# First loads of activations and weights in two unequal steps in place of four equal ones, in a decoder layer on eight cores

### What does this kernel compute?

```python
def rmsnorm(x, g):
    xf = x.astype(jnp.float32)
    inv = lax.rsqrt(jnp.mean(xf * xf, axis=-1, keepdims=True) + EPS)
    return (xf * inv).astype(x.dtype) * g

def layer(x, ...):
    h = rmsnorm(x, g_mix)              # D_MODEL = 1024, 8 groups of 128 rows
    z = h @ w_in
    u, q, k, v, gl = jnp.split(z, SPLITS, axis=-1)
    a = pool_mix(u, ...)
    o, k_state, v_state = attend(q, k, v, sinks)
    ga, gb = jnp.split(jax.nn.sigmoid(gl), 2, axis=-1)
    x = x + (ga * (a @ w_branch_pool) + gb * (o @ w_branch_attn)) @ w_out
    f, conv_state = conv_ffn(x, ...)   # D_FF = 2816
    return x + f, ...
```

### Which lines change?

The eight loads of row groups 0 to 7 and pair 0 (by two groups and four tiles) become four: groups 0 and 1 with tiles 0 to 3, then groups 2 to 7 with tiles 4 to 15. The order in the queue stays activations, weights, activations, weights, and the bytes are the same. TensorE, ScalarE and DVE wait for the second step where they waited for the second of four; their instructions stay as they are.

```diff
+K_FIRST = 2
-        x_in = [sem(f"x_in{n}") for n in range(4)]
-        w_first = [sem(f"w_first{n}") for n in range(4)]
+        x_in = [sem(f"x_in{n}") for n in range(2)]
+        w_first = [sem(f"w_first{n}") for n in range(2)]
...
             first = weights[0].rearrange("p (t c) -> p t c", c=P)
-            for n in range(4):
-                sp.dma_start(xT[:, 2 * n:2 * n + 2, :], x[:, 2 * n:2 * n + 2, :]).then_inc(x_in[n], 16)
-                sp.dma_start(ring[:, 0, 4 * n:4 * n + 4, :], first[:, 4 * n:4 * n + 4, :]).then_inc(w_first[n], 16)
+            for n, k in enumerate((slice(0, K_FIRST), slice(K_FIRST, KD))):
+                sp.dma_start(xT[:, k, :], x[:, k, :]).then_inc(x_in[n], 16)
+                tiles = slice(2 * k.start, 2 * k.stop)
+                sp.dma_start(ring[:, 0, tiles, :], first[:, tiles, :]).then_inc(w_first[n], 16)
...
                 if pair == 0:
-                    if n % 4 == 0:
-                        pe.wait_ge(w_first[n // 4], 16)
+                    if n == 0:
+                        pe.wait_ge(w_first[0], 16)
+                    elif n == 2 * K_FIRST:
+                        pe.wait_ge(w_first[1], 16)
...
             for n in range(4):
                 rows = slice(2 * n, 2 * n + 2)
-                a.wait_ge(x_in[n], 16)
+                if n == 0:
+                    a.wait_ge(x_in[0], 16)
+                elif 2 * n == K_FIRST:
+                    a.wait_ge(x_in[1], 16)
                 a.activation(sqx[:, rows, :], xT[:, rows, :], ACT.Square).then_inc(x_sq, 1)
...
             for k in range(KD):
-                if k % 2 == 0:
-                    dve.wait_ge(x_in[k // 2], 16)
+                if k == 0:
+                    dve.wait_ge(x_in[0], 16)
+                elif k == K_FIRST:
+                    dve.wait_ge(x_in[1], 16)
```

### Where does the old version spend its time?

The page is one execution under the profiler, slowest core; times in us unless marked ns, Lnnn a source line. Parts: engine busy times, 40 slices in busy tenths (PEclk is TensorE's granted clock), DMA queues, the critical chain, the costliest instruction groups (busy, mean ns, idle before and its releaser), DMA issues.

```text
span 239.6 us, 4367 instructions; the slowest of 8 cores (237.0 to 239.6 us)
## 1 busy us (share of the span) xinstructions
PE 225.5 (94%) x1818; PEld 219.4 (92%) x1818; DVE 86.6 (36%) x274; ACT 56.0 (23%) x136; POOL 30.7 (13%) x73
## 2 busy tenths in 40 slices
PE   6769999999999999999999999999999999999960
PEld 5649999999799999999999999999999999999950
DVE  1424259615020432112645546455464611010021
ACT  3242006510011001242623324233242431010010
POOL 0004301970000002440000000000000202112100
PEclk9799999999999999999999999999999999999995
DMA  6999999999999999999999999999999940000002
GB/s 137 222 318 307 316 318 240 313 311 349 309 319 321 336 324 334 342 328 339 336 334 339 327 339 328 321 297 291 289 275 278 268 167 0 3 0 3 0 0 94
DMA packets 10675, 60.34 MB, mean 252 GB/s; under 512 B 1504, under 2 KB 2416, under 8 KB 3872
## 3 DMA queue, kind: packets, MB, share of 16 engines
q1 hardware_dynamic: 10080, 58.91, 78.4%
q0 software_dynamic: 288, 0.84, 1.3%
q10 hardware_dynamic: 288, 0.32, 0.4%
HBM read 58.66 MB, written 1.40 MB: 251 GB/s over the span
## 4 chain that ended last, share of the span: by engine, by line
PE 85%; DMA 5%; DVE 4%; ACT 3%; SPq 1%; issue 0%; DVEq 0%
PE PS L319 63%; PE PS L474 17%; DMA xT<-x 5%; ACT prob L512 2%; PE PS L370 1%; PE PS L424 1%; PE PS L397 1%; SPq L263 1%; ACT L518 1%; SPq L262 1%; DVE big L639 0%; DVE prob L632 0%; DVE yg L754 0%; PE PS L409 0%; PE PS L339 0%
## 5 line engine op out<-in xcount | busy, mean ns | idle before, releaser
L319 PE MATMUL PS<-h2g,ring 128*128 128x138 f32 x704 | 83.4, 280 | 0.0
L319 PEld LDWEIGHTS PS<-h2g,ring 128*128 128x128 f32 x704 | 83.2, 189 | 0.0
L474 PE MATMUL PS<-act,ring 128*128 128x138 f32 x352 | 41.7, 280 | 0.0
L474 PEld LDWEIGHTS PS<-act,ring 128*128 128x128 f32 x352 | 41.6, 190 | 0.0
L535 ACT ACTIVATE conv<-ext,vec 128x138 f32<-128x138 f32 x44 | 19.7, 494 | 52.1 <-DVE ext L717 52.1
L319 PEld LDWEIGHTS PS<-hn,ring 128*128 128x128 f32 x256 | 30.6, 189 | 1.3 <-issue 0.8
L319 PE MATMUL PS<-hn,ring 128*128 128x138 f32 x256 | 31.5, 281 | 0.2 <-ACT gates L518 0.2
L729 DVE SCALAR_TENSOR_TENSOR conv<-ext,vec,conv 128x138 f32<-128x138 f32 x88 | 27.7, 357 | 0.8
L716 DVE TENSOR_TENSOR ext<-PS,inv 128x138 f32<-128x138 f32 x22 | 6.6, 302 | 33.4 <-PE PS L319 33.3
L319 PE MATMUL PS<-xg,ring 128*128 128x138 f32 (+1 forms) x128 | 17.0, 289 | 0.1
L319 PEld LDWEIGHTS PS<-xg,ring 128*128 128x128 f32 x128 | 16.1, 189 | 1.0 <-issue 0.6
(11 more groups left out here) (133 smaller groups left out, 166.8 us busy)
## 6 DMA issues: line engine op xcount, KB each, us to landing
ring<-weights SPq DMA_DIRECT2D x53, 1024.0 KB, 18.4
xT<-x SPq DMA_DIRECT2D x4, 266.0 KB, 7.1
ring<-weights SPq DMA_DIRECT2D x4, 256.0 KB, 8.2
u<-uext POOLq DMA_DIRECT2D x1, 336.0 KB, 8.0
table<-tables SPq DMA_DIRECT2D x1, 297.0 KB, 13.8
wgrp<-pool_w SPq DMA_DIRECT2D x1, 256.0 KB, 17.0
y<-yg SPq DMA_DIRECT2D x1, 207.0 KB, 2.5
y<-yg ACTq DMA_DIRECT2D x1, 207.0 KB, 4.0
```

What stands on the lines that cost most here:

```text
L319: ins = pe.matmul(out, w, row(n), start=n == 0, stop=n == count - 1)
L474: ins = pe.matmul(acc(f"down{m}")[:, 0:OWN], w, act[:, k, :], start=k == 0, stop=k == NFF - 1)
```

### How fast was the old version?

| | |
|---|---|
| time, median of 3 runs | 241.01 us (240.16 to 241.07) |
| the profiled execution | 241.39 us, span of its slowest core 239.6 us |
| spans of the eight cores | 237.0 to 239.6 us |
| TensorE busy (slowest core) | 225.5 us, 94% of the span |
| DVE, ScalarE, GpSimd busy | 86.6, 56.0, 30.7 us |
| weights and activations moved | 58.91 MB by the queue of SyncE |
| the four loads of `xT`, 266 KB each | 7.1 us from issue to landing (median) |
| the four first loads of weights, 256 KB each | 8.2 us (median) |
| loads of a pair, 1,024 KB each | 18.4 us (median) |

### Did it help?

The kernel now needs 0.56% more time.

The ratio of the times is 1.0056 (95% interval 1.0028 to 1.0083): the kernel is slower by 0.56%, about 1.35 us of 241. Medians of 11 runs each: 243.24 us after, 241.71 us before. The ratio uses only executions in the chip's fast state (the slow state, in which the cores of one die or both run longer at a lower granted clock, took up to 266.52 us), while the medians are over all eleven. The profiled execution took 241.99 us, its longest span is 240.1 us (core 4). It is the second fastest of the eleven and only 0.6 us over the profiled one before, so it shows less of the loss than most. Busy times on core 2, the core shown before, have hardly moved (TensorE 226.1 us, DVE 86.5, ScalarE 55.8, GpSimd 30.8); the change shows in the first 22 us.

What follows compares the result with a forecast made beforehand. Bound by arrival of the first loads, then TensorE. Second step complete at 13 to 14 us plus 5.7 us of multiplications: projections at 19 to 20 us against 19.16, 0 to 1 us later; 241.7 us expected, range 240.0 to 243.5.

Steps and rivals of the forecast that it cites:

- Direction and range: Whole kernel: 241.7 us expected, range 240.0 to 243.5; chances 0.14 faster, 0.50 within half a per cent, 0.36 slower.
- The landing of the second step: Loads of row groups 2 to 7: 1.57 MB at about 270 GB/s, 5.9 us, complete at 13 to 14 us.
- larger and fewer loads: Later loads: four issues fewer, packets of 6.2 KB in place of 2.1 KB, about 270 GB/s for the second step.
- The first weights at 7 to 9 us: First load step: weights land as before, between 7 and 9 us; their four multiplications are over by about 13 us.
- The term behind the landing: Twelve multiplications and the sum of squares after the second step: 13 times 0.44 us, 5.7 us; projections start at 19 to 20 us.
- TensorE would not wait for DVE in between: First pass: the DVE chain behind the activations, about 4.5 us, ends before TensorE needs it.
- The half clock: TensorE after a new gap: risk of a lower granted clock, worth one to two microseconds.
- the end moves with the start of the projections: From the query projections on: TensorE has no idle time that counts, so their start, 19.16 us before, sets the end.

### Why was the prediction right, and where its sum was not?

**What the change cost.** The main cause of the loss is TensorE's clock. With two steps TensorE has nothing to do between the four multiplications of the first step (row groups 0 and 1) and the landing of all twelve further tiles. On the four cores where the first weights came early (6.7 to 7.3 us) that gap was 2.9 to 4.1 us, and the first four to seven of the thirteen multiplications behind it started 0.89 us apart in place of 0.45, with a granted clock of 0.50, the 1.2 GHz level, from 14 to 18 us on the two cores with the longest gaps. A fifth core, with a gap of 0.93 us, stayed at the half pace that it had run at before the gap, and has the longest span. With this the twelve multiplications and the sum of squares took up to 9.0 us in place of 5.9, and the query projections started at 21.96 us on the slowest core, against 19.37 us on the slowest before. With 18 multiplications of ones at the start and 12 more in the gap, and the two steps as they are, the projections started by 19.29 us on every core and the kernel took 0.9983 (0.9960 to 1.0005) of the time before; with the 18 at the start alone it took 1.0067 (1.0044 to 1.0090). The page "TensorE: Matmul & The Clock Gate" of the Trainium skill has this pattern in its section "Loop structure matters more than you think": a loop with a long wait for a DMA ahead of its matmuls runs them with the clock gated down. This trace agrees: half pace after 3.88 us of waiting.

**Direction and range: right, the range with some luck.** The prediction forecast 241.7 us, 0.7 over the 241.01 us known for the kernel before, with a chance of 0.36 for slower against 0.14 for faster, in a range of 240.0 to 243.5 us. The measured ratio is 1.0056 (1.0028 to 1.0083) and the median 243.24 us. No change within half a per cent had been the likeliest case, with 0.50; 0.56% lies just beyond it. The range held by 0.26 us, although the projections on the slowest core started 2 us later than forecast (21.96 against 19 to 20 us).

**The landing of the second step: right.** The prediction put it at 13 to 14 us, 5.9 us behind the first weights at about 270 GB/s. The multiplications of the second step (row groups 2 to 7) started at 12.85 to 13.65 us on all cores. On the cores with early first weights this was 5.9 to 6.7 us behind them, on the late cores only 4.3 to 4.8 us. That larger and fewer loads help was also right: with the first loads in four steps as before, but TensorE waiting for all twelve further tiles as in the change, these multiplications started at 13.56 to 14.85 us, 0.8 us later in the median, and that kernel took 1.0151 (1.0113 to 1.0189) of the time before. Packet length and number of loads were not told apart.

**The first weights at 7 to 9 us: right, but read the wrong way round.** They landed at 6.7 to 9.1 us. The prediction followed the late core through its sum and did not ask about the early ones. The late ones had gaps of only 0.5 to 0.9 us, and three of these four cores went on at the full pace, with projections 0.2 to 1.4 us later than before; the fourth went on at half pace and started them at 21.31 us. The two latest starts, 21.80 and 21.96 us, are those of two early cores. That a small load lands that late while its core has moved far more (in the kernel before, one core had moved some 1.2 MB by 7.3 us, when its first weights were there, where the first activations, the vectors and the four tiles are 0.64 MB) fits the page "DMA: Bandwidth & Descriptors" of the Trainium skill, section "Why a DMA increments its semaphore by 16 and not by 1": the engines of one transfer finish independently, and it counts as complete with the last. No run here shows the single engines.

**The term behind the landing: the step that failed.** For the twelve multiplications and the sum of squares behind the landing, the prediction charged 13 times 0.44 us, 5.7 us, and had projections at 19 to 20 us. That is true of cores at the full pace (5.9 to 6.0 us, projections at 18.9 to 19.6 us on three; that TensorE would not wait for DVE in between was right too). On the five others the term was 7.6 to 9.0 us. The half clock stood in the text as a risk of one to two microseconds outside the sum; it was the case on most cores, cost up to 3.0 us, and the time is that of the slowest core, so one such core is enough. The trace of the kernel before already had the price, on core 1, where a gap of 2.32 us is followed by starts 0.88 us apart:

```profile
10.99 0.82 PE L339 MATMUL PS<-xg,ring 128*128 128x266 f32 x2 [2.32 <-DMA ring<-weights]
11.61 1.09 PE L342 MATMUL PS<-xg,ring 128*128 128x266 f32 x2
12.49 1.09 PE L339 MATMUL PS<-xg,ring 128*128 128x266 f32 x2
```

**What was left out at the end.** The prediction took it that the end moves with the start of the projections. In the two profiled executions the latest start moved by 2.6 us and the longest span by only 0.5 us (239.6 to 240.1 us). On the core with the latest start TensorE's last multiplications started 2.4 us later (232.6 against 230.2 us), but its last store landed in 2.4 us where it had taken 4.5. On another core, whose last store took 3.2 us both times, projections 2.4 us later made the span 2.6 us longer. Why the stores differ is open. In these two traces the last stores took up to 4.5 us where all cores end their multiplications within 1.1 us, and up to 3.2 us where they end over 3 us. But with multiplications of ones in the gap all cores ended within 0.7 us, and the last stores took 2.7 to 3.4 us, not 4.5. The profiled execution is also a mild one: in five other executions of the change one to four cores had a mean granted clock of 0.968 to 0.970 and spans of 240.8 to 241.7 us, where no core of the profiled one was below 0.981 or over 240.1 us. The loss of 1.35 us comes from all executions together; the steps of the sum can be read only from the profiled one.

**Why nothing was won.** Landing at 13.3 us with the full clock is worth as much as the four steps, no more: with the clock held up in the gap, the two steps took 0.9983 (0.9960 to 1.0005) of the time before. Nor is there time to be had from a faster first pass alone. The kernel before, with 18 multiplications of ones at the start in place of 8, had no half clock in its first pass and started its projections 0.8 to 1.8 us earlier on six cores, yet took 1.0012 (0.9981 to 1.0044). On the two other cores later ones of the first loads came late, and the longest span, 240.2 us, was that of the core whose projections started last, at 20.66 us.

### What carries over to other kernels?

When loads are merged, ask what TensorE does until the merged one is complete, and price the multiplications behind a gap at the clock of a row that stands behind such a gap in the same trace. Do this for the core with the earliest first load, too: here the gap was 2.9 to 4.1 us on the early cores and 0.5 to 0.9 us on the late ones. If the gap can't be closed, unused multiplications in it may cost nothing and give the clock back: here 12 in the gap took the kernel from 1.0067 of the time before, with a longer start alone, to 0.9983. And one profiled execution of eight cores can be milder than the median, so look at the spans and clocks of the others as well.

### What the hardware did that was not expected

- A shorter wait at first made a core slower in the end: first weights at 7.27 us gave projections at 21.96 us, at 9.10 us gave 19.56.
- A gap of 0.93 us was followed by half pace on a core that had run at half pace ahead of it too. Three cores that had also run at half pace came out of gaps of 0.46, 0.72 and 0.78 us at the full pace. What made the difference is not shown.
- The length of a gap alone did not decide. With 18 multiplications of ones at the start and the loads of the change, gaps of 2.24 to 2.70 us were passed at the full pace on five cores; in the kernel before, one of 2.32 us was followed by half pace.
- The clock column of the stretches is not always a witness: core 4 of the change showed 1.00 from 8 to 20 us, while its multiplications started 0.89 us apart up to 17.2 us. The distance of starts is the better one:

```profile
13.55 1.22 PE L344 MATMUL PS<-xg,ring 128*128 128x266 f32 x2 [0.93 <-DMA ring<-weights]
...
14.57 1.09 PE L347 MATMUL PS<-xg,ring 128*128 128x266 f32 x2
15.46 1.09 PE L344 MATMUL PS<-xg,ring 128*128 128x266 f32 x2
```
